# Expert weights in halves of 1 MB, squares on ScalarE, first weights split first, exponentials earlier

**Trace summary.** The page is one execution under the profiler, slowest core; times in us unless marked ns, Lnnn a source line. Parts: engine busy times, 40 slices in busy tenths (PEclk is TensorE's granted clock), DMA queues, the critical chain, the costliest instruction groups (busy, mean ns, idle before and its releaser), DMA issues.

```text
span 2179.0 us, 36910 instructions
## 1 busy us (share of the span) xinstructions
PE 2062.2 (95%) x16420; PEld 1778.0 (82%) x16420; DVE 1123.6 (52%) x1264; ACT 821.9 (38%) x980; POOL 274.5 (13%) x129
## 2 busy tenths in 40 slices
PE   6999999999999999999999999999988899999997
PEld 6999889999999999889999999998878344444443
DVE  6565565676556555565686555657666211111111
ACT  4444345634334343346644434547023111111111
POOL 3312111002112212212002112011000000000000
PEclk9999999999999999999999999999989799999999
DMA  6555433454554555443454554533028699999994
GB/s 228 182 190 174 174 127 126 169 180 174 178 191 176 192 200 177 156 154 117 155 188 168 187 178 171 218 126 116 3 98 345 250 427 426 424 425 424 426 427 194
DMA packets 61697, 470.65 MB, mean 216 GB/s; under 512 B 11233, under 2 KB 12385, under 8 KB 13281
## 3 DMA queue, kind: packets, MB, share of 16 engines
q1 hardware_dynamic: 61536, 468.27, 56.4%
HBM read 467.20 MB, written 1.05 MB: 215 GB/s over the span
## 4 chain that ended last, share of the span: by engine, by line
PE 78%; DVE 8%; DMA 6%; ACT 4%; POOL 2%; issue 1%; SPq 0%; DVEq 0%; ACTq 0%; POOLq 0%
PE psum L330 40%; PE psum L342 13%; PE psum L1869 8%; DMA down<-in_experts_dram 6%; PE psum L1908 4%; DVE weights_low L690 2%; PE psum L1126 2%; ACT weights_high L542 2%; PE psum L1178 2%; PE psum L1850 1%; POOL probabilities L2328 1%; DVE inputs_a_low L694 1%; PE psum L1889 1%; PE psum L1025 1%; DVE inputs_b_low L694 1%
## 5 line engine op out<-in xcount | busy, mean ns | idle before, releaser
L542 ACT ACTIVATE weights_high<-weights_raw 128x2048 fp32r<-128x2048 f32 x246 | 470.3, 1914 | 717.8 <-PE psum L330 469.1
L690 DVE TENSOR_TENSOR weights_low<-weights_raw,weights_high 128x2048 fp32r<-128x2048 f32 x246 | 573.0, 2332 | 321.4 <-ACT weights_high L542 320.8
L330 PE MATMUL psum<-inputs_a_high,weights_high 128*128 128x256 f32 x1744 | 502.2, 288 | 22.4 <-DVE weights_low L690 20.7
L330 PE MATMUL psum<-inputs_a_low,weights_high 128*128 128x256 f32 x1744 | 494.9, 284 | 0.0
L330 PE MATMUL psum<-inputs_a_high,weights_low 128*128 128x256 f32 x1744 | 494.7, 284 | 0.0
L330 PEld LDWEIGHTS psum<-inputs_a_high,weights_high 128*128 128x128 f32 x1744 | 336.1, 193 | 29.5 <-DVE weights_low L690 21.6
L330 PEld LDWEIGHTS psum<-inputs_a_low,weights_high 128*128 128x128 f32 x1744 | 336.3, 193 | 0.5
L330 PEld LDWEIGHTS psum<-inputs_a_high,weights_low 128*128 128x128 f32 x1744 | 335.9, 193 | 0.0
L330 PE MATMUL psum<-inputs_b_high,weights_high 128*128 128x256 f32 x896 | 257.1, 287 | 2.4 <-DVE inputs_b_low L694 2.2
L330 PE MATMUL psum<-inputs_b_low,weights_high 128*128 128x256 f32 x896 | 255.3, 285 | 0.0
L330 PE MATMUL psum<-inputs_b_high,weights_low 128*128 128x256 f32 x896 | 255.2, 285 | 0.0
(11 more groups left out here) (493 smaller groups left out, 2836.5 us busy)
## 6 DMA issues: line engine op xcount, KB each, us to landing
weights_raw<-in_stream_dram SPq DMA_DIRECT2D x245, 1024.0 KB, 4.8
gate_up<-in_experts_dram SPq DMA_DIRECT2D x64, 2048.0 KB, 26.9
down<-in_experts_dram SPq DMA_DIRECT2D x64, 1024.0 KB, 25.6
rel_bias<-in_bias_dram SPq DMA_DIRECT2D x1, 2304.0 KB, 8.0
memory_turned<-in_memT_dram SPq DMA_DIRECT2D x2, 1024.0 KB, 7.7
residual_turned<-in_xT_dram SPq DMA_DIRECT2D x1, 1024.0 KB, 6.9
out_dram<-output_rows SPq DMA_DIRECT2D x4, 256.0 KB, 2.4
gate_a_blocks<-in_wa_dram SPq DMA_DIRECT2D x4, 128.0 KB, 5.3
```

Source lines behind the costliest of these rows:

```text
L330: last = nc.tensor.matmul(ps[:, bank, f * SEQ:(f + 1) * SEQ], x, y, start=(k == 0 and n == 0 and f == 0), stop=(k == kt - 1 and n == 2), s ...
L542: nc.scalar.activation(t.high[:, q % NBUF, :], t.raw[:, q % NBUF, :], ACT.Copy).then_inc(m["high_done"], 1)
L690: V.tensor_tensor(t.low[:, q % NBUF, :], t.raw[:, q % NBUF, :], t.high[:, q % NBUF, :].bitcast(F32), ALU.subtract).then_inc(m["split_done" ...
```

**Old kernel.**

| what | value |
|---|---|
| median of three executions | 2180.57 us (2177.79 to 2180.59) |
| the profiled execution, its own time | 2180.74 us |
| its span in the trace | 2179.0 us |
| PE busy | 2062.2 us, 95% |
| DVE busy | 1123.6 us, 52% |
| ACT busy | 821.9 us, 38% |
| POOL busy | 274.5 us, 13% |
| mean over the span from HBM | 215 GB/s |

**Reference program.**

```python
def rmsnorm(x, g):
    x32 = x.astype(jnp.float32)
    y = x32 * lax.rsqrt(jnp.mean(x32 * x32, axis=-1, keepdims=True) + EPS)
    return (y * g.astype(jnp.float32)).astype(x.dtype)
...
    for l in range(DEPTH):
        x = x + 0.5 * swiglu(rmsnorm(x, ffn1_norm[l]), ffn1_w_gate[l], ffn1_w_up[l], ffn1_w_down[l])
        h = rmsnorm(x, mix_norm[l])
        # window attention, a gated linear recurrence and memory attention on h, merged by gates
        x = x + merged @ w_out[l]
        x = x + 0.5 * swiglu(rmsnorm(x, ffn2_norm[l]), ffn2_w_gate[l], ffn2_w_up[l], ffn2_w_down[l])
...
# second block: dilated attention and an RWKV time mix, then for each token the best group of
# experts (softmax of 4), in it the best two of 8 (softmax), and their weighted sum of
hid = jax.nn.silu(xb @ w_expert_gate[e]) * (xb @ w_expert_up[e])      # 1024 -> 512, 32 experts
return hid @ w_expert_down[e]                                          # 512 -> 1024
```

**Change tried.** The load of a gate-and-up unit into a used buffer becomes two loads of 1 MB, each of four of the eight contraction blocks; for a pair of units they go out as first halves, then second halves. TensorE signals after each four contraction blocks, and each load waits for the signal of its half. ScalarE makes the squares of the residual (four pieces of 512 a partition in four places), and GpSimd adds the three that follow to the first. At the start the first chunk is split before the input, and the second after it. In the routing, both exponentials come ahead of the normed rows on ScalarE, and VectorE works towards the assignment from the experts' exponential alone; the low part of the second row block and the group's probability are made later.

```diff
+    t.squares_more = place("squares_more", [512], t.squares_at + 4096)
...
+def squared_before(no):
+
+
+    return 4 * no + (no > 0)
...
+    def square(b):
+        dst = (t.sums[:], t.squares[:], t.squares_more[:], t.gs[:].rearrange("p f q -> p (f q)"))[b]
+        nc.scalar.activation(dst, c.xT[:, 2 * b:2 * b + 2, :].rearrange("p f q -> p (f q)"), ACT.Square).then_inc(m["squared"], 1)
+
     def tail(l, which, gain, dst):
         no = 3 * l + TAILS[which]
-        for k in range(KT):
-            if k % 2 == 0:
-                act.wait_ge(m["x_ready"], 4 * no + k // 2 + 1)
-            input_high(c.xT, k, gain, dst)
+        for b in range(4):
+            act.wait_ge(m["x_ready"], 4 * no + b + 1)
+            if dst is not None:
+                for k in (2 * b, 2 * b + 1):
+                    input_high(c.xT, k, gain, dst)
+            square(b)
...
+    high(0)
     act.wait_ge(m["x_here"], 48)
     for k in range(KT):
         input_high(c.xT, k, gain(0, "ffn1"), t.hsA)
-    high(0)
     high(1)
+    for b in range(4):
+        square(b)
     lam = t.par[:, :, PAR["lam"]]
     do(nc.scalar.activation(t.rate[:], lam, ACT.Exp, scale=-1.0))
-    do(nc.scalar.activation(t.rate[:], t.rate[:], ACT.Ln, bias=1.0), m["rate_done"])
+    do(nc.scalar.activation(t.rate[:], t.rate[:], ACT.Ln, bias=1.0), m["squared"])
     for l in range(DEPTH):
...
+        tail(l, "ffn1", None, None)
...
+    low(0)
     dve.wait_ge(m["x_here"], 48)
     for k in range(KT):
         input_low(0, "ffn1", c.xT, k, gain(0, "ffn1"), t.hsA)
-    low(0)
     low(1)
-    dve.wait_ge(m["rate_done"], 1)
+    dve.wait_ge(m["squared"], 5)
...
-        if g >= GU_UNITS:
-            sp.wait_ge(m["gu_used"], (g - GU_UNITS) // 2 + 1)
-        sp.dma_start(t.gu[g % GU_UNITS][:], a["experts"][p * 4 + s][:, 0:DOWN]).then_inc(m[f"gu_loaded_{g % GU_UNITS}"], 16)
+        sp.dma_start(t.gu[g][:], a["experts"][p * 4 + s][:, 0:DOWN]).then_inc(m[f"gu_loaded_{g}"], 16)
+
+    def gate_up_half(g, half):
+        p, s = g // 4, STEP_ORDER[g % 4]
+        dst, src = (x.rearrange("p (a k n) -> p a k n", a=2, k=KT) for x in (t.gu[g % GU_UNITS][:], a["experts"][p * 4 + s][:, 0:DOWN]))
+        sp.wait_ge(m["gu_used"], (g - GU_UNITS) // 2 * 2 + half + 1)
+        at = slice(half * 4, half * 4 + 4)
+        sp.dma_start(dst[:, :, at, :], src[:, :, at, :]).then_inc(m[f"gu_loaded_{g % GU_UNITS}"], 16)
+
+    def gate_up_pair(g):
+        for half in range(2):
+            gate_up_half(g, half)
...
+    def gate_up_last(g):
+        for half in range(2):
+            gate_up_half(g, half)
...
-        for g in range(4 * p + GU_UNITS, 4 * p + GU_UNITS + 4):
-            gate_up(g)
+        gate_up_pair(4 * p + GU_UNITS)
+        gate_up_pair(4 * p + GU_UNITS + 2)
         for g in range(4 * p + DOWN_UNITS, 4 * p + DOWN_UNITS + 4):
             down(g)
-    for load, g in ((gate_up, 59), (down, 58), (down, 59), (gate_up, 60), (gate_up, 61), (down, 60), (down, 61), (gate_up, 62), (gate_up, 63), (down, 62), (down, 63)):
+    for load, g in ((gate_up_last, 59), (down, 58), (down, 59), (gate_up_last, 60), (gate_up_last, 61), (down, 60), (down, 61), (gate_up_last, 62), (gate_up_last, 63), (down, 62), (down, 63)):
...
-            pe.wait_ge(m[f"gu_loaded_{g % GU_UNITS}"], g // GU_UNITS * 16 + 16)
+            pe.wait_ge(m[f"gu_loaded_{g % GU_UNITS}"], g // GU_UNITS * 32 + 16)
         for k in range(KT):
             for e in range(2):
                 g = 4 * p + 2 * half + e
                 w = t.gu[g % GU_UNITS][:].rearrange("p (a k n) -> p a k n", a=2, k=KT)[:, :, k, :]
                 out = ps[e * SLOTS:(e + 1) * SLOTS, half, :].rearrange("p (a n) -> p a n", a=2)
                 last = mm(out, t.xgath[:, k, e * SLOTS:(e + 1) * SLOTS], w, start=(k == 0), stop=(k == KT - 1))
-        last.then_inc(m["gu_used"], 1)
+            if k % 4 == 3:
+                last.then_inc(m["gu_used"], 1)
...
+    act.wait_ge(m["logits_shifted"], 2)
+    A(t.e8[:, 1], t.e8[:, 1], ACT.Exp).then_inc(m["logits_exp"], 1)
+    A(t.g4[:, 1], t.g4[:, 1], ACT.Exp).then_inc(m["logits_exp"], 1)
     for h in range(TT):
         A(t.xn[0][:, h, :], c.x[:, h, :], ACT.Identity, scale=t.stat3[:, 2, h:h + 1]).then_inc(m["rows_normed"], 1)
-    act.wait_ge(m["logits_shifted"], 1)
-    A(t.g4[:, 1], t.g4[:, 1], ACT.Exp).then_inc(m["logits_exp"], 1)
-    act.wait_ge(m["logits_shifted"], 2)
-    A(t.e8[:, 1], t.e8[:, 1], ACT.Exp).then_inc(m["logits_exp"], 1)
     def silu(p, half):
-        act.wait_ge(m["gu_used"], p * 2 + half + 1)
+        act.wait_ge(m["gu_used"], 2 * (p * 2 + half) + 2)
...
-    dve.wait_ge(m["rows_in"], 4)
-    dve.wait_ge(m["rows_normed"], 2)
-    V.scalar_tensor_tensor(t.xn[1][:, 1, :], c.x[:, 1, :], t.stat3[:, 2, 1:2], t.xn[0][:, 1, :].bitcast(F32), ALU.mult, ALU.subtract).then_inc(m["rows_split"], 1)
     dve.wait_ge(m["logits_exp"], 1)
-    do(V.tensor_reduce(one[:, 3], g4[:, 1], AX.X, ALU.add))
-    do(V.reciprocal(one[:, 3], one[:, 3]))
-    dve.wait_ge(m["logits_exp"], 2)
     do(V.tensor_reduce(one[:, 4], e8[:, 1], AX.X, ALU.add))
     do(V.reciprocal(one[:, 4], one[:, 4]))
     do(tt(e8[:, 1], e8[:, 1], spread(one[:, 4], N_PER), ALU.mult))
@@ -2057,9 +2081,9 @@
         last = tt(t.assigned[:, h, :].rearrange("p (g e) -> p g e", g=N_GRP), g4[:, 0, h].unsqueeze(2).to_broadcast([P, N_GRP, N_PER]),
                   e8[:, 2, h].unsqueeze(1).to_broadcast([P, N_GRP, N_PER]), ALU.mult)
     do(last, m["assigned_ready"])
-    do(tt(one[:, 7], one[:, 5], one[:, 6], ALU.add))
-    do(V.reciprocal(one[:, 7], one[:, 7]))
-    do(tt(one[:, 7], one[:, 7], one[:, 3], ALU.mult))
+    dve.wait_ge(m["rows_in"], 4)
+    dve.wait_ge(m["rows_normed"], 2)
+    V.scalar_tensor_tensor(t.xn[1][:, 1, :], c.x[:, 1, :], t.stat3[:, 2, 1:2], t.xn[0][:, 1, :].bitcast(F32), ALU.mult, ALU.subtract).then_inc(m["rows_split"], 1)
...
+    dve.wait_ge(m["logits_exp"], 2)
+    do(V.tensor_reduce(one[:, 3], g4[:, 1], AX.X, ALU.add))
+    do(V.reciprocal(one[:, 3], one[:, 3]))
+    do(tt(one[:, 7], one[:, 5], one[:, 6], ALU.add))
+    do(V.reciprocal(one[:, 7], one[:, 7]))
+    do(tt(one[:, 7], one[:, 7], one[:, 3], ALU.mult))
...
-    def x_squares(l, which):
-        first, more = squares(c.xT)
-        for b in range(4):
-            if which is None:
-                pool.wait_ge(m["x_here"], 48)
-            else:
-                pool.wait_ge(m["x_ready"], 4 * (3 * l + TAILS[which]) + b + 1)
-            (more if b else first)(b)
+    def x_squares(no):
+        for b, part in enumerate((t.squares[:], t.squares_more[:], t.gs[:].rearrange("p f q -> p (f q)")), 1):
+            pool.wait_ge(m["squared"], squared_before(no) + b + 1)
+            do(G.tensor_tensor(t.sums[:], t.sums[:], part, ALU.add), m["squares_in"] if b == 3 else None)
...
+    x_squares(0)
     for l in range(DEPTH):
         ffn(l, "ffn1")
-        x_squares(l, "ffn1")
+        x_squares(3 * l + 1)
         G.tensor_tensor(t.xg[:], c.xT[:], t.par[:, l, PAR["mix"]].unsqueeze(2).to_broadcast([P, KT, SEQ]), ALU.mult).then_inc(m["gain_done"], 1)
         for u in range(5):
             H, L = len(UNITS[u][1]), UNITS[u][2]
             pool.wait_ge(m["inverse_ready"], 5 * l + u + 1)
             S = t.S[:, u % 2, :].rearrange("p (h s) -> p h s", h=H)
             G.tensor_tensor(S, S, t.stats[:, u % 2, 2, 0:H].unsqueeze(2).to_broadcast([P, H, L]), ALU.mult).then_inc(m["probs_ready"], 1)
-        x_squares(l, "mix")
+        x_squares(3 * l + 2)
         ffn(l, "ffn2")
-        x_squares(l, "ffn2")
+        x_squares(3 * l + 3)
...
```

More of the change, by code:

```diff
@@ L1768, in gate_up @@
         p, s = g // 4, STEP_ORDER[g % 4]
-        if g >= GU_UNITS:
-            sp.wait_ge(m["gu_used"], (g - GU_UNITS) // 2 + 1)
-        sp.dma_start(t.gu[g % GU_UNITS][:], a["experts"][p * 4 + s][:, 0:DOWN]).then_inc(m[f"gu_loaded_{g % GU_UNITS}"], 16)
+        sp.dma_start(t.gu[g][:], a["experts"][p * 4 + s][:, 0:DOWN]).then_inc(m[f"gu_loaded_{g}"], 16)
[8 more added lines that the diff above has]
+            gate_up_half(g, half)
+            gate_up_half(g + 1, half)
+    def gate_up_last(g):
+        for half in range(2):
+            gate_up_half(g, half)
     def down(g):
@@ L2318, in pool_program @@
     G.memset(t.wx[:], 0.0).then_inc(m["zeroed"], 1)
-    x_squares(0, None)
+    x_squares(0)
     for l in range(DEPTH):
         ffn(l, "ffn1")
-        x_squares(l, "ffn1")
+        x_squares(3 * l + 1)
         G.tensor_tensor(t.xg[:], c.xT[:], t.par[:, l, PAR["mix"]].unsqueeze(2).to_broadcast([P, KT, SEQ]), ALU.mult).then_inc(m["gain_done"], 1)
@@ L2340 @@
               "lru_gates_read", "decay_done", "room_done", "room_root", "scanned", "lru_out", "lru_high", "lru_split", "merged", "merged_high", "merged_split",
-              "rate_done", "x_turned", "prepared", "second_here", "natural_read", "turned_read", "chunk_squared", "qk_scaled", "qk_turned",
```

(1 more changed line is left out.)

**Effect.** The kernel needs nearly the same time, 0.33% less.

The changed kernel took 2172.91 us (median of five, 2169.21 to 2176.84) against 2180.57 us of the kernel before (median of five, 2177.79 to 2182.83): a ratio of 0.9967 with a 95% interval of 0.9954 to 0.9979. It is faster, by 7.7 us, a third of the 20.6 us that were forecast, and outside the range that was given. Its profiled execution has a span of 2170.9 us.

What follows compares the result with a forecast made beforehand. TensorE, busy 95% of the span, gains only by shorter waits; at the experts the DMA engines set the pace. Start 8.5, squares 4, experts with routing 10 make 22.5 us; with 2.5 kept back, 2160 us, range 2150 to 2172.

Steps and rivals of the forecast that it cites:

- 2.5 us were kept back: Whole kernel: allowance taken off the summed 22.5 us for more and smaller loads and ScalarE's added squares ahead of weight splits.
- Halves: Experts: weight stream released at half of the first 32 matmuls restarts 4.5 us earlier, and this passes to the end.
- the rival: Reloaded expert weights: 4 KB pieces cost a tenth of the rate, adding 28 us, about 2186 us; slower by over 0.2%: 0.05.
- The start: Start: first chunk split while input arrives, TensorE begins with first input block, second chunk ready by about 21 us; 8.5 us off.
- The squares: Squares of the residual, holding TensorE twice, 7.1 us in all: ScalarE makes them, GpSimd keeps one addition behind each; 4 us off.
- The routing: Routing: the 2.88 us split and the wait ahead of it leave the assignment's way; first expert pair about 5.5 us earlier.

**Why the prediction was wrong.**

The direction was right; the size was not: 2160 us were forecast and 2172.9 us measured. The main cause is that loading the gate-and-up weights in halves cut rows of 16 KB a partition into pieces of 4 KB, and this took 12 GB/s, 3%, from the stream that sets the pace of the experts. It was taken for a remote risk, and 2.5 us were kept back for more and smaller loads and other things.

**Halves (the step that failed).** The prediction had the stream start again 4.5 us earlier because buffers are given back in halves, and pass that on to the end. The early restart came: the first reload was issued 5.7 us after the first expert matmul instead of 9.4, so 3.7 us. But the stream then ran at 413 instead of 425 GB/s with the DMA engines as fully busy as before, and took 439.7 us instead of 426.6. Net, the stage of the experts, from VectorE's first operation on the gathered rows up to the last pair of experts but one, became 8.2 us longer (441.2 instead of 433.0), where it was to become 4.5 us shorter; this difference of 12.7 us is as large as the whole miss of 12.9. (The other terms missed too, and nearly cancelled; they are summed at the end of this section.) With the halves as the only change the kernel took 2187.5 us, 7.5 us more than before; with everything but the halves it took 2167.6 us, 5.3 us less than with them. That it is the pieces and not the number of loads or their order is shown by two kernels. Whole loads made of 4 KB pieces ran at 413 GB/s and had a stage 9.8 us longer than whole loads of 16 KB pieces (there the spacing of the rows in DRAM changed too). Halves laid out as one 8 KB piece ran at 421 GB/s, had a stage 8.6 us shorter than halves of 4 KB pieces, and took 2158.0 and 2162.8 us in two sets of executions, about the time that was forecast. Even there the stage was only some 0.4 us shorter than in the kernel before, not 4.5, though the reload was issued as early as in the changed kernel. The 1% of the rate that is still missing would account for it, and no run here shows the gain of the halves at its forecast size.

**A tenth was the wrong price for the rival.** The strongest rival in the prediction was this mechanism, at an assumed tenth of the rate and 28 us. The mechanism was right and its size was 3% and 13 us. It was treated as a thing that happens or not, where it should have been a term of the sum. Nor could the trace before have priced it well, since its expert stream mixes pieces of 16 and 8 KB at a constant rate.

**The start.** Splitting the first weights before the input was to bring 8.5 us, because the second chunk of weights would be ready by about 21 us. Its matmuls did begin at 21.14 instead of 29.82 us, 8.7 us earlier, but that the number fits is luck. The chunk was ready at 16.15 us, and TensorE then waited about 2 us, until 20.09 us, for the sum of the squares of the input: ScalarE makes these squares after both chunks, and GpSimd ended its last addition at 20.04 us. Behind that wait the granted clock was 0.50 (1.2 GHz) from 22 to 24 us, and the second chunk's 48 matmuls took 7.35 us instead of 5.86. They ended at 28.49 instead of 35.68 us, so the start brought 7.2 us. The eight low parts of the input took 3.25 us instead of 8.90, now that GpSimd no longer makes its squares beside them.

**The squares.** They were to bring 4 us. With the squares given back to GpSimd everywhere but at the start, the changed kernel took 2176.4 us, 3.5 us more (4.4 us more against the kernel before, run beside each); executions of either scatter over some 7.5 us. The size was about right, the account was not. The prediction looked at two waits of 3.5 us. Each of the two stages that hold them became some 8 us shorter, since the slow matmuls behind the wait went too (48 of them took 7.67 us behind it, with a granted clock of 0.50 in the first 4 us, and take 5.86 us now). In return VectorE now runs its splits without a break, and GpSimd's last addition was stretched from about 1.6 to 5.9 us beside them; where this happened, TensorE waited 3.6 us and restarted at half the clock (granted 0.50), and the same stage took 5.7 and 6.2 us more than where it did not. It happened in some traces and not in others of the same program. Four sets of four to six executions of kernels that differ from the changed one only at the experts scatter over 12 to 22 us, and five executions of the changed kernel over 8; those of the kernel with GpSimd's squares over 7.5 us in eleven, and of the kernel before over 9 us in fourteen. A few such places would give this, but they were not counted over the timed executions.

**The routing.** Moving the exponentials forward was to bring 5.5 us; the stretch from the first squared row to VectorE's gathered rows fell from 29.09 to 26.19 us, 2.9 us. The assignment moved to a time when GpSimd scales and splits rows. Two small operations of VectorE that took 0.17 us now took 1.66 and 2.00 us, 3.3 us more together, which would account for the 2.6 us that are missing. The timeline of the changed kernel:

```profile
1679.54 1.89 POOL L2159 TENSOR_TENSOR residual<-residual,routing_stat 128x1024 f32<-128x1024 f32 x1 [20.80 <-ACT normed_rows_high L1995]
...
1679.80 1.66 DVE L2047 TENSOR_TENSOR routing_e<-routing_e,routing_one 128x16 f32<-128x16 f32 x1
...
1681.51 2.37 POOL L2161 TENSOR_TENSOR normed_rows_low<-residual,normed_rows_high 128x1024 fp32r<-128x1024 f32 x1
...
1681.91 2.00 DVE L2044 TENSOR_TENSOR routing_e<-routing_e,routing_one 128x16 f32<-128x16 f32 x1
```

The Trainium skill, page "SBUF — State Buffer", section "Who interferes with whom", says that a VectorE instruction with two inputs in SBUF and a GpSimd instruction that reads SBUF do not share: the one that issues second waits until the first is done. The two small operations agree with it: they end within 0.05 us of GpSimd's at 1681.43 and 1683.88 us. The stretched addition of GpSimd does not: it started first, at 1149.70 us, before two splits of VectorE that ran from 1150.04 to 1154.52, and ended only at 1155.64, a microsecond after both. In the trace of a kernel with the same program up to there the addition, again 0.3 us ahead of the splits, took 1.57 us and the splits were 1.1 us longer, which agrees with the section. What decides between the two stays open.

**The sum by the traces.** The first expert matmul came 14.5 us earlier, where 18 were forecast for start, squares and routing together: 7.2 us at the start, 2.9 in the routing, and 4.4 in the stages between. The stage of the experts up to the last pair but one became 8.2 us longer, and 16 of the last matmuls happened to run at a higher granted clock (3.68 us at 1.00 instead of 5.37 us at 0.68), 1.7 us. That is 8.0 us; the span fell by 8.1. The 3.5 us that were missing before the experts were thus made up by the 2.5 us kept back and by this clock, which is luck. These are single traces: the kernel before and the one with only the halves have the same program up to the experts, and the second came to the routing 5.3 us earlier, so the shares of the stages before the experts are not known better than that. The stage of the experts is: with 4 KB pieces it took 441.2 to 443.9 us in four traces, with 8 or 16 KB pieces 432.5 to 434.1 in four.

Not settled: halves of 8 KB pieces are 10 and 15 us faster than halves of 4 KB by the medians, where the stage shows 8.6. GpSimd additions stretched less often would do it, but the two traces do not show it (they came to the gathered rows at 1701.3 and 1697.1 us, the changed kernel at 1695.3).

**What to carry to other kernels.**

When a load is cut in smaller parts, look at how long the contiguous piece in each partition becomes, and put its price into the sum: here 3% of the rate of the stream, which outweighed a restart that came 3.7 us earlier, while a layout that keeps each half in one piece cost 1%. An earlier release helps a stream that is limited by its rate only once, at the restart; a lower rate costs at every byte. When a chain of small VectorE operations is moved forward, look at what GpSimd does at its new time, and compare kernels stage by stage where the same program scatters.

**What the runs showed of the hardware.**

The rate at three sizes fits one fixed time per piece. A unit is 24 KB a partition, and each of 16 engines moved 26.3 GB/s with pieces of 8 KB only (421 GB/s): 311 ns a piece. All times of a piece here are estimates from these rates. With 16 KB and 8 KB pieces at 425 GB/s the 16 KB piece comes to 614 ns, and with four 4 KB pieces and one of 8 KB at 413 GB/s a 4 KB piece comes to 160 ns. A straight line through the first two has about 9 ns at size zero (6 to 13 with the 424 to 427 GB/s of the single slices) and gives 160 ns for 4 KB as well. So 21,888 more pieces over 16 engines are an estimated 12 us, where the streams showed 13. The Trainium skill, page "DMA: Bandwidth & Descriptors", section "Why small descriptors are slow (HBM only)", tells of a fixed overhead per packet with 256 bytes as its example; the runs agree in kind, and show that at 4 KB it is still about 5% of a piece's time. Its rule of at least 1 MiB per DMA (section "Rules for kernel authors") was kept by the halves and did not protect them.

A wait of 3.6 us of TensorE cost more than itself. Behind the wait before 1155.70 us the 48 matmuls that take 5.8 to 5.9 us elsewhere took 7.6 us; the granted clock was 0.50 from 1155.70 to 1160 us and 1.00 from 1165 us on. The chain of the changed kernel (start us, us):

```profile
1155.70 1.87 PE psum L363 x8
1157.57 7.58 PE psum L337 x48
...
1165.58 5.76 PE psum L337 x48
```
